# Hybrid recurrence, sparse-attention and MoE layer on one core: other places for the index search, the fourth mask and the residual sums within VectorE's attention steps

### What does this kernel compute?

```python
def block(c):
    ...
    idx_score = jnp.where(key_pos < end, idx_score, -jnp.inf)
    _, sel = lax.top_k(idx_score, k_top)            # k_top = min(256, 512 // 4) = 128
    ...
    s = jnp.einsum('bchd,bckhd->bchk', qb, k_sel) * scale
    dist = jnp.abs(q_pos[None, :, None] - sel).astype(jnp.float32)
    s = s - slopes[None, None, :, None] * dist[:, :, None, :]
    s = jnp.where((sel < end)[:, :, None, :], s, -jnp.inf)
    p = jax.nn.softmax(s, axis=-1)
    return jnp.einsum('bchk,bckhd->bchd', p, v_sel.astype(jnp.float32))
...
mix = jnp.concatenate([o_a, o_b], axis=-1) @ w_out[l]
h = layer_norm(ALPHA * h + mix, ln1_g[l], ln1_b[l])
ffn = moe_ffn(h, ...)
h = layer_norm(ALPHA * h + ffn, ln2_g[l], ln2_b[l])
```

### What was edited?

The order of VectorE's program within the attention steps is changed; no instruction is added, removed or resized, and no other engine's program changes. The last seven of tile 3's 16 rounds were taken one in each of the steps 0 to 6, between `scores` and `normed`, `equal_to_least` in step 7 and `mask` in step 8, at the same place. Now they come after `normed` (and after the recurrence's gated output `mixer_a`): round 9 in step 0, rounds 10 to 12 in step 1, rounds 13 to 15 in step 8, and `equal_to_least` with `mask` in step 9. `residual` was the last thing but one of its step and is now the first, ahead of `scores`; `row_stats` stays last.

```diff
             RES_STEP = {9: (0, 0), 10: (0, 1), 12: (1, 0), 13: (1, 1)}
+            TOP_AT = {0: (9, 10), 1: (10, 13), 8: (13, 16)}
             for g in range(PAIRS + 1):
+                if g in RES_STEP:
+                    residual(*RES_STEP[g])
                 if g < PAIRS:
                     scores(2 * g)
                     scores(2 * g + 1)
-                last_round = TOPK // 8 - TOP_AHEAD
-                if g < last_round:
-                    top_rounds(3, TOP_AHEAD + g, TOP_AHEAD + g + 1)
-                if g == last_round:
-                    equal_to_least(3)
-                if g == last_round + 1:
-                    mask(3)
                 if g:
                     normed(2 * g - 2)
                     normed(2 * g - 1)
                 if g in MIXER_STEP:
                     mixer_a(MIXER_STEP[g])
-                if g in RES_STEP:
-                    t, half = RES_STEP[g]
-                    residual(t, half)
-                    if half:
-                        row_stats(t)
+                if g in TOP_AT:
+                    top_rounds(3, *TOP_AT[g])
+                if g == 9:
+                    equal_to_least(3)
+                    mask(3)
+                if g in RES_STEP and RES_STEP[g][1]:
+                    row_stats(RES_STEP[g][0])
```

### Where does the old version spend its time?

How to read it: one execution, slowest core, us unless ns; L and a number is a source line. 1 busy time by engine, 2 the same in 40 slices (tenths; PEclk the granted TensorE clock), 3 DMA queues, 4 the chain that set the end, 5 groups by cost and what they waited for, 6 DMA issues and landing times.

```text
span 977.8 us, 17385 instructions
## 1 busy us (share of the span) xinstructions
PE 941.8 (96%) x6758; PEld 421.8 (43%) x6758; DVE 371.0 (38%) x951; ACT 235.1 (24%) x470; POOL 135.0 (14%) x155
## 2 busy tenths in 40 slices
PE   6999999988999989999999999999999999999996
PEld 4444478764445643333333333333333333333342
DVE  1056897376453683122222222222222222221488
ACT  1234712363331302111111111222111111112123
POOL 3000141110000021111111111111111111111000
PEclk9999999998999999999999999999999999999999
DMA  9014123025100869999999999999999999999993
GB/s 300 6 43 173 43 86 130 1 87 223 47 1 1 335 224 348 376 410 400 409 419 410 403 420 411 415 418 409 422 412 414 420 401 416 422 412 413 423 412 150
DMA packets 60810, 285.15 MB, mean 292 GB/s; under 512 B 9921, under 2 KB 20417, under 8 KB 33889
## 3 DMA queue, kind: packets, MB, share of 16 engines
q1 hardware_dynamic: 46656, 250.90, 63.7%
q0 software_dynamic: 14112, 33.68, 9.0%
HBM read 271.96 MB, written 29.36 MB: 308 GB/s over the span
## 4 chain that ended last, share of the span: by engine, by line
PE 83%; DVE 13%; issue 1%; DMA 1%; ACT 1%; SPq 0%; DVEq 0%; ACTq 0%
PE ps L1827 35%; PE ps L1850 17%; PE ps L1678 6%; PE ps L1812 5%; PE ps L1511 5%; PE ps L1596 4%; DVE arena L1031 2%; DVE top L1029 2%; DVE arena L1373 2%; PE ps L1727 1%; DMA arena<-in_w_in 1%; PE ps L1658 1%; PE ps L1648 1%; PE ps L1668 1%; PE ps L1521 1%
## 5 line engine op out<-in xcount | busy, mean ns | idle before, releaser
L1827 PE MATMUL ps<-arena 128*32 128x512 f32 x3072 | 341.5, 596 | 1.1 <-ACT arena L693 1.1
L693 ACT ACTIVATE arena<-ps 128x512 f32<-128x512 f32 (+5 forms) x260 | 139.4, 575 | 287.4 <-PE ps L1850 147.5
L1827 PEld LDWEIGHTS ps<-arena 128*32 128x32 f32 x3072 | 95.3, 110 | 204.5 <-issue 201.6
L1850 PE MATMUL ps<-arena 128*32 128x512 f32 x1536 | 173.6, 592 | 0.0
L1320 DVE SCALAR_TENSOR_TENSOR arena<-ps,slot_v,arena 128x256 f32<-128x256 f32 x48 | 23.2, 484 | 284.2 <-ACT arena L892 284.2
L664 POOL DMA_INDIRECT y_rows<-arena,idx_s x48 | 49.1, 1022 | 445.8 <-DVE arena L1327 445.8
L1850 PEld LDWEIGHTS ps<-arena 128*32 128x32 f32 x1536 | 49.8, 110 | 113.7 <-issue 113.6
L892 ACT ACTIVATE arena<-ps 128x256 f32<-128x256 f32 x48 | 18.4, 384 | 297.8 <-PE ps L1827 297.8
L1511 PE MATMUL ps<-arena 128*128 128x512 f32 x176 | 78.7, 605 | 2.5 <-DMA arena<-in_w_in 2.5
L1327 DVE COPY arena<-ps 128x512 f32<-128x512 f32 x48 | 33.2, 692 | 121.7 <-PE ps L1850 121.7
L1812 PEld LDWEIGHTS ps<-ident,arena 128*128 128x128 f32 x384 | 46.6, 194 | 42.4 <-issue 38.9
(11 more groups left out here) (268 smaller groups left out, 730.6 us busy)
## 6 DMA issues: line engine op xcount, KB each, us to landing
arena<-in_w_e_gate SPq DMA_DIRECT2D x64, 1024.0 KB, 9.8
arena<-in_w_e_up SPq DMA_DIRECT2D x64, 1024.0 KB, 12.8
arena<-in_w_e_down SPq DMA_DIRECT2D x64, 1024.0 KB, 13.3
arena<-y_rows SPq DMA_DIRECT2D x12, 1024.0 KB, 13.5
arena<-in_w_in SPq DMA_DIRECT2D x8, 1024.0 KB, 5.1
arena<-in_w_out SPq DMA_DIRECT2D x2, 2048.0 KB, 9.4
arena<-y_rows SPq DMA_DIRECT2D x8, 512.0 KB, 8.0
arena<-in_x SPq DMA_DIRECT2D x4, 512.0 KB, 5.5
```

The source lines that it names most:

```text
L693: return a.activation(o, i, ACT.Copy)
L1827: last = m(ps[c * QUAD:(c + 1) * QUAD, 2 + i2(r), :], xgT[:, i2(r), k * P + c * QUAD:k * P + (c + 1) * QUAD], w[:, :, k], start=k == 0, st ...
L1850: last = m(ps[c * QUAD:(c + 1) * QUAD, 5 + half, :], heT_x[:, i2(r), k * P + c * QUAD:k * P + (c + 1) * QUAD], w[:, k, half * 512:(half + ...
```

### What were the times without the change?

| what | value |
| --- | --- |
| median of 3 executions | 980.63 us (977.49 to 981.94) |
| profiled execution | 979.53 us, its span 977.8 us |
| busy in the span: PE, DVE, ACT, POOL | 96%, 38%, 24%, 14% |
| attention steps on DVE | about 195 to 288 us |

### What happened to the run time?

The kernel now needs 1.1% less time.

The changed kernel took 968.45 us (median of 5 executions, 966.23 to 970.81), the kernel before 980.46 us (median of 5 beside it). The ratio is 0.989 with a 95% interval of 0.9869 to 0.9911: 8.7 to 12.8 us faster. The forecast was 973.1 us, with 970.0 as its lower bound, so the direction was right and the gain was larger than the range allowed.

What follows compares the result with a forecast made beforehand. VectorE was taken to pace attention steps 3 to 8; about 3 us from waits for normed probabilities, 2.0 from residual sums and 2.5 from the clock made 7.5 us, giving 973.1 us, range 970.0 to 977.8.

Steps and rivals of the forecast that it cites:

- VectorE paces steps 3 to 8, and taking its work into idle stretches shortens them: Attention steps 3 to 8: VectorE sets the pace; moving search rounds and the fourth mask's 5 us into idle stretches helps.
- ScalarE's wait at 1.1 us: Step 4 of the attention: TensorE's wait for ScalarE, 1.1 us, was forecast to stay.
- Of 4.7 us of waits for the normed probabilities, 3 come back: TensorE's transposes, four waits for VectorE's normed probabilities: about 3 of 4.7 us return, some small waits come anew.
- Residual sums ahead of the scores give back 2.0 of the 2.3 us waited for them: TensorE's scores, two waits for a bank that a residual sum holds: 2.0 of 2.3 us return.
- The clock gives back 2.5 us: Projection's first half, 9.14 against 7.13 us, and small products: TensorE fed more evenly regains 2.5 us by the clock.
- All of it reaches the end: The 7.5 us lie ahead of routing and the experts' loads, so they should reach the end in full.
- The strongest way to the other side: Attention: TensorE stays fragmented, waiting for ScalarE; low clock through the projection, experts absorb the remainder: 980 us; no separate chance.

### Why the gain was right in kind and too small in the forecast

**The main cause.** In step 7 the first 2.6 us of the fourth mask's work stood on VectorE between the scores and the scaling of the probabilities, right before TensorE's output projection for tile 0. TensorE's transposes waited 2.22 us for it, and the granted clock then stood at 0.50 (1.2 GHz) over the transposes, the value products and part of the first projection half, which took 9.14 us instead of 7.11. With only this piece and the rest of the mask moved to step 9 (and the residual sums ahead), and all search rounds at their old place, that half started 3.0 us earlier and ran 2.0 us shorter: 5.0 us, about half of the 10.3 us that the trace shows as gained in the attention. With the wait alone put back into the changed kernel by three stand-in instructions, the half grew to 8.23 us and 3.2 us of the gain were lost, less than 5.0; what such a wait costs depends on when the full clock returns, which differed between executions. In the three traces that have the wait the half took 9.14, 8.23 and 7.83 us, in the four that don't it took 7.10 to 7.13 us.

**The rest of the sum.** The residual sums ahead of the scores gave 3.8 us (1.6 us in steps 9 to 11, 2.2 us in steps 12 to 15), the same in the kernel that had this part alone. The five search rounds taken out of the steps 2 to 6 gave 1.4 us up to the first projection half, by the difference between the changed kernel and the one with the rounds left in place. 5.0 + 3.8 + 1.4 = 10.2 us, against 10.3 us read from the two traces. Each of these terms is read from one trace of each kernel. With the rounds left in place the residual sums gave only 3.2 us, as the first of them waited longer for the load of the layer's input and held up the scores behind it.

**Step by step.**

1. *VectorE paces steps 3 to 8, and taking its work into idle stretches shortens them.* Right in steps 5 to 7. Wrong for steps 3 and 4: the value products of step 4 started 21.3 us after step 0's scores in both kernels, held by ScalarE's Silu between two table loads of 1.28 us. The forecast kept ScalarE's wait at 1.1 us, but it grew to 2.4 us as VectorE's vanished: one wait turned into another. This is why 7 us less of VectorE's work in steps 2 to 6 were worth 1.4 us. And of the fourth mask's 5 us only the first 2.6 stood in these steps; the rest stood in step 8 and ran beneath the projection half already before the change.
2. *Of 4.7 us of waits for the normed probabilities, 3 come back.* A little low: 2.2 us in step 7 and 1.4 us from the rounds, 3.6 us.
3. *Residual sums ahead of the scores give back 2.0 of the 2.3 us waited for them.* This term was mis-sized most, and it is the step that failed: the residual sums gave 3.8 us. Two things were left out. The idle time of a row isn't the delay: each of the two waits is in the trace as 1.1 us, but it made the two products of a pair run one behind the other, 2.05 and 2.23 us apart, where they otherwise start together. Of these 4.3 us of delay 2.5 came back; part of the rest turned into a new wait of 1.0 us for the probabilities in step 15. And the second wait was followed by a stretch of low clock of its own (a granted clock of 0.80 and 0.63 in the two windows from 279 to 285 us), which cost 1.3 us. That part is luck of the execution: in the kernel with the search and the mask alone moved the same wait was followed by the full clock.
4. *The clock gives back 2.5 us.* It gave 2.0 us in the projection half and some 0.8 us in the transposes and value products ahead of it (1.15 and 1.12 us before, 0.80 and 0.66 us without the wait), 2.8 us, and with the 1.3 us behind the residual sum 4.1 us in all. The step was right in kind: the nine-microsecond projection half was read correctly as a matter of the clock. But the forecast named no single wait as its cause.
5. *All of it reaches the end.* Right: from the last tile's projection to the end the two traces show 671.9 and 671.8 us.
6. *The strongest way to the other side: short steps as fragmented as before, low clock through the projection.* It didn't happen. The low clock behind step 3 stayed, but the projection ran at 1.00.

The trace accounts for 10.3 us; the forecast had 7.5, and the medians differ by 12.0 us, with an interval of 8.7 to 12.8 that holds 10.3. With 10.3 us the forecast would have been 970.3 us, just inside its own range; the measured 968.45 us lies outside by the remaining 1.7 us as well, and these have no cause that was shown. Two further sets of executions of the kernel before, on other occasions, had medians of 978.99 and 979.72 us instead of 980.46, so part of them may lie in that median. The part of the program ahead of the change, the same in all kernels, varied between 190.3 and 195.8 us in seven profiles; in the kernel before, its first 60 us had a mean granted clock of 0.97, in the changed kernel's 1.00. A range whose lower bound lay 10.6 us below the median before was too narrow for this.

**Granted clock, how to read it.** The Trainium skill, "TensorE: Matmul & The Clock Gate", section "What's actually happening", says that the gate knows only two rates, half and full. The traces agree: windows of 3 us inside a slow stretch read 0.50, those around it 1.00, and the values between, such as 0.66, are windows that hold both.

### What carries over to other kernels?

Before a long run of matmuls, look at the wait right in front of it: 2.2 us of waiting cost 5.0 us in the kernel before and 3.2 us when it was put back into the changed one, and work of another engine that isn't needed at once is best taken beneath the long matmuls instead of ahead of them. Size a bank's late release by when the product would have started without it, not by the idle time that the row shows: two products that would run side by side come one behind the other. And before counting what a relieved engine will save, ask which engine is ready last once it is gone: here a table switch on ScalarE took over the steps that VectorE had left.

### What did the hardware show that was not expected?

- A short wait can be enough for a low clock, but isn't always. Four times TensorE waited 1.11 to 1.15 us for a residual sum. In step 14 of the kernel before, a granted clock of 0.80 and 0.63 followed in the next two windows of 3 us; in step 11 of the kernel with the search and the mask alone moved, a projection half of 8.07 us instead of 7.13 followed. Behind the other two, step 11 of the kernel before and step 14 of the kernel with the search and the mask alone moved, the full clock stayed.
- A wait of 1.84 to 2.22 us in front of the same projection half was followed by 9.14, 8.23 and 7.83 us for it in three kernels, one trace of each. In all three the half was slower than 7.13 us; by how much differed.
- The two score products of a pair run side by side, four matmuls in 0.92 us, and one product alone takes 0.91 us. A wait between the two costs this overlap besides its own length.
